# A streaming encoder layer on 8 cores: projections and attention put in one pass, newest tokens first, with a running maximum

## The chip, the cores and the metric

The kernel runs on all 8 cores of one Trainium2 chip, as one program; the cores exchange nothing. The metric is the device time in microseconds of the slowest core. A core has TensorE (PE), VectorE (DVE), ScalarE (ACT), GpSimd (POOL) and SyncE (SP), whose queue issues nearly all of this kernel's transfers.

## What is computed

One layer of a streaming encoder: width 1024, a prompt of 2048 tokens and 8 running streams with 16 new tokens each. Cut to what matters:

```python
def attend(q, k, v, bias, valid):
    s = jnp.einsum('bqhd,bkhd->bhqk', q, k).astype(jnp.float32) * SCALE + bias
    s = jnp.where(valid, s, -jnp.inf)
    p = jax.nn.softmax(s, axis=-1)
    return jnp.einsum('bhqk,bkhd->bqhd', p.astype(v.dtype), v)
...
    h = rmsnorm(x, norm_mix_pre)
    qa, ka, va, logf, qb, kb, vb = project_in(h, w_in, b_forget)
    oa = fox_fn(qa, ka, va, logf)
    ob = band_fn(qb, kb, vb)
    oa = rmsnorm(oa.reshape(oa.shape[:-2] + (WIDTH_A,)), gain_out_a)
    ob = rmsnorm(ob.reshape(ob.shape[:-2] + (WIDTH_B,)), gain_out_b)
    mix = jnp.concatenate([oa, ob], axis=-1) @ w_out
    x = x + rmsnorm(mix, norm_mix_post)
    hf = rmsnorm(x, norm_ffn_pre)
```

A SwiGLU block follows. There are 8 heads of 64 in group A ("fox": causal over all tokens, its bias is the difference of running sums of log forget gates) and 8 in group B ("band": the own chunk of 64 and the 8 before it, with a learned bias by distance). The reference computes in float32.

## The kernel before

Each core owns 256 query tokens of the prompt and one stream of 16 tokens. It projects keys and values of group A for all 2048 tokens (those past its own are masked, so that all cores do the same work), of group B for the last 768, and queries for its own. Float32 accuracy comes from splitting each operand into a high and a low half in the fp32r format, and three products (high*high, high*low, low*high) for each of 8 slices of the 1024 inputs: 24 matmuls for one unit of 128 outputs or tokens (`three`, `L72` to `L79`). ScalarE makes a high half, VectorE the low one by a subtraction.

The program has three parts, one behind the other.

`front` (from `L123`) makes the projections in blocks of 512 tokens, oldest first, in the order of `front_tiles`. Tiles of ka and vb are 512 columns wide, those of q 272 (256 own tokens and the 16 of the stream). ScalarE squares x (`L493`), splits x and the weights (`L514`, `L526`) and evicts value tiles; VectorE evicts the others (`L643`) and sums the squares. The forget gates are worked out once, on 2048 tokens, with one Exp and one Ln. All keys, values and queries go out to memory and come back.

`attend` (from `L912`) works off a list of jobs: 8 fox jobs (4 pairs of heads, 2 blocks of 128 queries, 15 or 16 tiles of 128 keys in 4 groups), 8 band jobs (5 tiles in 2 groups) and 2 for the stream with its cache. `attend_order` puts the scores of the job two ahead beside the turns of the present one. A group passes through: score (TensorE, `L1262`; `L1268` adds the causal mask), biased (VectorE, `L1558`: adds the bias, writes the negated sum and its running minimum in one instruction), after the last group of the job one Exp over the whole row on ScalarE (`L1410`), turn (transposes, `L1311`), a copy of the turned tile from PSUM (`L1421` ScalarE, `L1569` VectorE), values (`L1347`). At the end of the job the output is turned once (`L1362`) and scaled. A job of the whole row needs one maximum and one turned output. k and q pieces are split in between (`L1397` high, `L1471` low). The bias rows of fox, 1 MB for a pair, are broadcast from memory (`load_bias`).

`tail` (from `L1680`) makes the output projection, the norms and the SwiGLU; the change leaves it nearly as it is.

Within each engine the order is the program's own; waits on semaphores join them. TensorE works its queue strictly in order, so that a piece of attention that is not ready holds up all behind it.

## Time and profile before

| | us |
|---|---|
| median of 3 runs (lowest, highest) | 757.79 (757.49, 758.36) |
| profiled execution | 756.6 |
| its span on core 3, the slowest | 754.9 |
| spans of the 8 cores | 743.4 to 754.9 |
| PE busy | 676.3 (90%) |
| DVE busy | 379.3 (50%) |
| ACT busy | 312.4 (41%) |
| POOL busy | 25.3 (3%) |
| DMA queue of SP and ACT | 45.0% of 16 engines' span |

The profile is one execution, taken on the slowest core. Its span runs from the first to the last instruction; the device time has 1.7 us around it. The granted clock of TensorE is given in shares of full speed. A busy time of PE is the sum of what its instructions cover, and is no peak rate. The profile's strip of 40 slices shows PE at 90% or more in slices 2 to 14, mostly between 60% and 90% in slices 18 to 28, and at 90% or more from there on, but for the last.

### The profile page before, as it was taken

To read this page: it belongs to the slowest core of one execution; us is meant where nothing else is said; L and a number is where in the kernel's file an instruction comes from. 1 tells how busy PE (TensorE), PEld (TensorE's weight loads), DVE (VectorE), ACT (ScalarE), POOL (GpSimd) and SP (SyncE) were. 2 spreads that over 40 slices of the span, in tenths; PEclk is the share of its full clock that TensorE was granted. 3 is DMA by queue.
4 is the path that set the end of the run, shared out by engine and by line. 5 is a ranking of instruction groups with operands and counts; after the bars stand their busy time and mean duration, and the time that the engine had idled before them with its cause. 6 is when DMAs were issued, how large, how long until landed. Compare 5 with 4: busy or idle time off the path is not lost. (4 is left out here: it accounts for less than half of the span.)

```text
span 754.9 us, 14189 instructions; the slowest of 8 cores (743.4 to 754.9 us)
## 1 busy us (share of the span) xinstructions
PE 676.3 (90%) x5897; PEld 624.9 (83%) x5897; DVE 379.3 (50%) x772; ACT 312.4 (41%) x532; POOL 25.3 (3%) x50
## 2 busy tenths in 40 slices
PE   4999999999999989966889887669799999999993
PEld 3999898999999988645667765569699999999993
DVE  3590543512126235164867565466767556656323
ACT  5453225111123111245567664576454444444410
POOL 1100000000000000010011000010000000000000
PEclk9999999999999999987899998879799999999997
DMA  9711433412227314488297561466226555546201
GB/s 266 238 71 56 140 69 115 141 65 71 71 75 226 106 50 116 149 231 253 65 230 160 163 192 50 139 228 223 72 97 223 206 184 170 210 154 230 77 2 59
DMA packets 48280, 106.42 MB, mean 141 GB/s; under 512 B 9680, under 2 KB 27872, under 8 KB 41792
## 3 DMA queue, kind: packets, MB, share of 16 engines
q1 hardware_dynamic: 48216, 105.51, 45.0%
q8 instruction: 47, 0.77, 0.4%
q14 instruction: 17, 0.14, 0.1%
HBM read 90.95 MB, written 14.54 MB: 140 GB/s over the span
## 5 line engine op out<-in xcount | busy, mean ns | idle before, releaser
L76 PE MATMUL frt_pp<-frt_xh,kept_split 128*128 128x264 f32 (+3 forms) x352 | 109.3, 311 | 11.6 <-DVE frt_xl L651 11.2
L78 PE MATMUL frt_pp<-frt_xh,frt_wk_lo 128*128 128x264 f32 (+3 forms) x352 | 108.3, 308 | 0.0
L77 PE MATMUL frt_pp<-frt_xl,kept_split 128*128 128x264 f32 (+3 forms) x352 | 107.7, 306 | 0.0
L1847 PE MATMUL tail_pg<-tail_hh,tail_wh 128*128 128x272 f32 x352 | 103.1, 293 | 2.3 <-DVE tail_hl L2026 2.3
L1848 PE MATMUL tail_pg<-tail_hl,tail_wh 128*128 128x272 f32 x352 | 102.4, 291 | 0.0
L1849 PE MATMUL tail_pg<-tail_hh,tail_wl 128*128 128x272 f32 x352 | 102.3, 290 | 0.0
L76 PE MATMUL frt_pp<-frt_wv_hi,frt_xh 128*128 128x260 f32 (+3 forms) x328 | 99.6, 304 | 1.9 <-DVE frt_wv_lo L657 1.9
L77 PE MATMUL frt_pp<-frt_wv_lo,frt_xh 128*128 128x260 f32 (+3 forms) x328 | 98.9, 301 | 0.0
L78 PE MATMUL frt_pp<-frt_wv_hi,frt_xl 128*128 128x260 f32 (+3 forms) x328 | 98.8, 301 | 0.0
L76 PEld LDWEIGHTS frt_pp<-frt_xh,kept_split 128*128 128x128 f32 x352 | 67.3, 191 | 14.7 <-issue 11.1
L643 DVE SCALAR_TENSOR_TENSOR kept_more<-frt_pp,frt_rrow 128x512 f32<-128x512 f32 (+3 forms) x32 | 19.1, 598 | 101.9 <-PE frt_pp L78 101.6
L77 PEld LDWEIGHTS frt_pp<-frt_xl,kept_split 128*128 128x128 f32 x352 | 67.4, 192 | 2.8
L78 PEld LDWEIGHTS frt_pp<-frt_xh,frt_wk_lo 128*128 128x128 f32 x352 | 67.4, 191 | 2.7
L1847 PEld LDWEIGHTS tail_pg<-tail_hh,tail_wh 128*128 128x128 f32 x352 | 67.2, 191 | 2.6 <-issue 2.4
L1970 DVE TENSOR_TENSOR tail_wl<-kept_rows,tail_wh 128x2048 fp32r<-128x2048 f32 (+1 forms) x20 | 49.8, 2491 | 35.6 <-ACT tail_wh L1906 35.6
L1848 PEld LDWEIGHTS tail_pg<-tail_hl,tail_wh 128*128 128x128 f32 x352 | 67.3, 191 | 0.0
L1849 PEld LDWEIGHTS tail_pg<-tail_hh,tail_wl 128*128 128x128 f32 x352 | 67.1, 191 | 0.0
L76 PEld LDWEIGHTS frt_pp<-frt_wv_hi,frt_xh 128*128 128x128 f32 (+1 forms) x328 | 59.5, 181 | 5.8 <-issue 2.2
L78 PEld LDWEIGHTS frt_pp<-frt_wv_hi,frt_xl 128*128 128x128 f32 (+1 forms) x328 | 59.5, 181 | 3.6
L77 PEld LDWEIGHTS frt_pp<-frt_wv_lo,frt_xh 128*128 128x128 f32 (+1 forms) x328 | 59.4, 181 | 3.7
L1421 ACT ACTIVATE att_pts<-att_pt 128x512 f32<-128x512 f32 (+3 forms) x77 | 37.4, 521 | 58.9 <-PE att_pt L1311 57.9
L1311 PE MATMUL att_pt<-kept_eye,att_sx 64*128 64x64 f32 x656 | 33.5, 243 | 28.4 <-DVE att_pts L1569 11.5
(229 smaller groups left out, 1312.7 us busy)
## 6 DMA issues: line engine op xcount, KB each, us to landing
kept_rows<-in_w_gu SPq DMA_DIRECT2D x15, 1024.0 KB, 5.3
kept_raw<-in_w_slab SPq DMA_DIRECT2D x24, 512.0 KB, 4.8
kept_rows<-mid_neg_c SPq DMA_DIRECT2D x8, 1024.0 KB, 11.5
kept_rows<-in_x_ctx SPq DMA_DIRECT2D x7, 1024.0 KB, 9.5
kept_raw<-in_w_gu SPq DMA_DIRECT2D x7, 1024.0 KB, 5.0
kept_rows<-in_w_dn SPq DMA_DIRECT2D x5, 1408.0 KB, 7.3
kept_raw<-in_w_dn SPq DMA_DIRECT2D x3, 1408.0 KB, 6.8
out_va<-kept_more SPq DMA_DIRECT2D x16, 256.0 KB, 2.1
```

The source lines that it names most:

```text
L76: nc.tensor.matmul(out, a_hi(k), b_hi(k), start=(k == 0), stop=False, skip_group_check=True)
L77: nc.tensor.matmul(out, a_hi(k), b_lo(k), start=False, stop=False, skip_group_check=True)
L78: last = nc.tensor.matmul(out, a_lo(k), b_hi(k), start=False, stop=(k == kk - 1), skip_group_check=True)
L643: nc.vector.scalar_tensor_tensor(so[e % NSO][:, 0:halves * w].rearrange("p (h w) -> p h w", h=halves), pp[e % NPP][:, 0:halves, 0:w], SCAL ...
L1311: last = nc.tensor.transpose(pt[x][:, to:to + 64], sx[n % NSX][r, e, c:c + P], eye[r, r])
L1421: nc.scalar.activation(pts[G % NPT][:, :, 0:k, 64 * x:64 * x + 64], pt[x][:].rearrange("p (e j q) -> p e j q", e=2, q=64)[:, :, 0:k, :], A ...
L1847: nc.tensor.matmul(out, h_w[:, a, k, :], hh[:, k, :], start=(k == 0), stop=False, skip_group_check=True)
L1848: nc.tensor.matmul(out, h_w[:, a, k, :], hl[:, k, :], start=False, stop=False, skip_group_check=True)
L1849: last = nc.tensor.matmul(out, l_wt[:, a, k, :], hh[:, k, :], start=False, stop=(k == KD - 1), skip_group_check=True)
L1970: nc.vector.tensor_tensor(split(q)[1][:, 0:cols], raw[q % NR][:, 0:cols], f32(split(q)[0][:, 0:cols]), ALU.subtract).then_inc(s_wl, 1)
```

## The change

`trunk` takes the place of `front` and `attend`. It has two phases, both written as a list of slots; each slot has a fill (projection units, 24 matmuls each, or half of one), perhaps one round of attention, and perhaps events of the stream job.

Phase one (60 units) makes all queries, group B whole, and the keys and values of group A for the newest tokens and the stream. The two stream jobs stand in it as `EVENTS` beside units. Phase two has the other 40 units, tokens newest first, and 48 rounds of attention. A round is one pair of heads, one block of 128 queries and up to 4 key tiles: 16 of band (3 or 2 tiles, in 16 slots of half a unit) and 32 of fox (a quarter of the keys each). A pair's 128 by 128 output is kept in SBUF; each round shifts the maximum, scales the output by the exponential of the shift (alpha) and adds its own. So each round has its own turned output: 48 in place of 16. Two rounds form a set, four for band; the k and q of a set are loaded and split for it (20 sets in place of 8 pairs).

In a slot TensorE's order is: values of the round two back, turn of the round one back, score of its own round, turned output of the round two back, fill. The last three rounds have no fill.

Moved to POOL: the sums of squares (`reduce`), the scaling of x by its gain (`gain_up`, one instruction over 2048 columns), the forget gates' arithmetic (11 steps for each of 8 chunks), and, new, the shift of the maximum and the running sums. ScalarE makes all copies of turned tiles and all alphas; its Exp and Ln of the gates come 8 times, each with reloads of its function table. All projection tiles are at most 272 columns wide.

```diff
-def front_tiles():
-    out = []
-    for b in range(NBLK):
-        out += [("ka", b, m) for m in range(GW // P)]
-        out += [("va", b, i) for i in range(BLK // P + (b == NBLK - 1))]
-    out += [("q", 0, m) for m in range(2 * GW // P)]
-    out += [("kb", h, m) for m in range(GW // P) for h in range(2)]
-    out += [("vb", 0, i) for i in range(-(-TB // P))]
-    return out
-def attend_order():
-def value_order(order):
...
+def phase_one():
+    out = [[("q", 0)], [("q", 1), ("tot", 0), ("tot", 1)], [("q", 2)], [("q", 3), ("spr", 0), ("spr", 1)]]
+    out += [[("q", m)] for m in range(4, 8)]
...
+    units = [("va", i, h) for i in (16, 14, 15, 12, 13, 10, 11) for h in (1, 0)]
+    units += [("kb", m, n) for m in range(CH) for n in EARLY]
+    units += [("vb", i, h) for h in range(2) for i in (16, 10, 11, 12, 13, 14, 15)]
+    units += [("ka", m, n) for n in EARLY for m in range(CH)]
+    for u in units:
...
+def phase_two():
+    out = []
+    for n in (4, 5, 6):
+        a, b = tiles_of(n)
+        units = [("va", a, 1), ("va", b, 1), ("va", a, 0), ("va", b, 0)] + [("ka", m, n) for m in range(CH)]
+        small = {3: [("tot", n + 1)], 4: [("lft", n)], 5: [("spr", n + 1)]}
+        if n == 6:
...
+def rounds_of(k):
+    if k < 4:
+        return [(k, i, g) for i in range(2) for g in range(2)]
+    return [(k, i, 0) for i in range(2)]
...
+def round_tiles(r):
+    k, i, g = r
+    kind, p, b = set_of(k)
+    qt = OWN0 // P + i
+    if kind == "band":
+        return [qt - 2, qt - 1, qt] if g == 0 else [qt - 4, qt - 3]
+    first = 12 - 4 * b
...
+        if 2 <= u < 10:
+            slots.append(Slot(first, band.pop(0)))
+            slots.append(Slot(second, band.pop(0)))
+        else:
+            slots.append(Slot(first + second, work.get(u)))
...
+    for n in (4, 5, 6):
+        u0 = 8 * (n - 4)
+        at(UNIT_SLOT[u0 + 1], ("sq", n + 1))
+        at(UNIT_SLOT[u0 + 2], ("gn", n + 1))
+        at(UNIT_SLOT[u0 + 3], ("fgt", n - 1))
+        at(UNIT_SLOT[u0 + 4], ("dg", n + 1), ("xh", n + 1, 0))
+        at(UNIT_SLOT[u0 + 5], ("xh", n + 1, 1))
+        at(UNIT_SLOT[u0 + 6], ("rows", n - 1))
...
+        f = 2 + 2 * k
+        at(UNIT_SLOT[f - 1], ("k", k), ("qs", k), ("near", k))
...
+        early = UNIT_SLOT[f - 3] if f >= 3 else P2 - 2
+        if k < 16:
+            at(early, ("k", k))
+        at(early, ("q", k))
+        at(UNIT_SLOT[f - 2] if k < 4 or k >= 16 else UNIT_SLOT[f - 1], ("bias", k))
+        at(UNIT_SLOT[f - 1] if k < 4 else UNIT_SLOT[f], ("v", k))
...
+                def gain_up(n):
...
+                    step(s_gn, nc.gpsimd.tensor_tensor(x, x, gain[:, :, None].to_broadcast([P, KD, WID[n]]), ALU.mult))
+                def shift(x):
...
+                    a, b = state(r)[0], before_state(r)
+                    pool.wait_ge(s_bi, 2 * x + 2)
+                    if FOLLOW[x] >= 2:
+                        pool.wait_ge(s_al, FOLLOW[x] - 1)
+                def add_sums(x):
...
+                        return
+                    pool.wait_ge(s_al, FOLLOW[x] + 1)
+                    step(s_ls, nc.gpsimd.tensor_tensor(lsum[:, y, :], lsum[:, y, :], alpha[:, FOLLOW[x] % 2, :], ALU.mult))
+                def values(x):
...
+                    pe.wait_ge(s_cp, 2 * x + 2)
+                    if x == 0:
+                        pe.wait_ge(t_ev, 2)
+                    else:
+                        pe.wait_ge(s_up, x)
...
+                for s in range(NSLOT + 2):
+                    for x in rounds_in(s - 2):
+                        values(x)
+                    for x in rounds_in(s - 1):
+                        turn(x)
+                    for x in rounds_in(s):
+                        score(x)
+                    for x in rounds_in(s - 2):
+                        turn_out(x)
+                    if s < NSLOT:
+                        for ev in SLOTS[s].events:
+                            stream_event(ev)
+                        for e, half in SLOTS[s].fill:
+                            if ENTS[e][0] in SMALL:
+                                small(e)
+                            else:
+                                product(e, half)
+                def exps(x, e):
...
+                    act.wait_ge(s_bi, 2 * x + e + 1)
+                    if e == 0 and x >= 4:
+                        act.wait_ge(s_ls, ls_upto(x - 4))
+                    nc.scalar.activation(sx[x % 2][:, e, :w], sx[x % 2][:, e, :w], ACT.Exp, bias=nmv[:, a, e:e + 1], scale=-1.0,
+                                         accum_out=sums[:, a, e:e + 1]).then_inc(s_ex, 1)
+                def alphas(x):
...
+                    act.wait_ge(s_dn, FOLLOW[x] + 1)
+                    if FOLLOW[x] >= 2:
+                        act.wait_ge(s_ls, ls_upto(x - 1))
+                        act.wait_ge(s_up, x - 1)
+                    nc.scalar.activation(alpha[:, FOLLOW[x] % 2, :], dnm[:, FOLLOW[x] % 2, :], ACT.Exp).then_inc(s_al, 1)
+                for s in range(NSLOT + 1):
+                    for x in rounds_in(s - 1):
+                        copies(x)
+                        alphas(x)
+                    for e in EVICT_SLOT.get(s, ()):
+                        if not by_dve(ENTS[e]):
+                            evict(e)
+                    for x in rounds_in(s):
+                        for e in range(2):
+                            exps(x, e)
+                def biased(x):
...
+                    for e in range(2):
+                        if is_first(r):
+                            start = 3.0e38
+                        else:
+                            start = nmv[:, before_state(r), e:e + 1]
+                        nc.vector.tensor_tensor_reduce(sx[x % 2][:, e, 0:w], S[e][:, :w], bb[u][:, e, c0:c0 + w], -1.0, start,
+                                                       ALU.add, ALU.min,
+                                                       nmv[:, a, e:e + 1]).then_inc(s_bi, 1)
+                def update(x):
...
+                    dve.wait_ge(s_al, FOLLOW[x] + 1)
+                    f = FOLLOW[x] % 2
+                    for e in range(2):
+                        c = slice(64 * e, 64 * e + 64)
+                        last = nc.vector.scalar_tensor_tensor(mine_o[:, c], mine_o[:, c], alpha[:, f, e:e + 1], po[:, P + 64 * e:P + 64 * e + 64],
+                                                              ALU.mult, ALU.add)
...
+                for s in range(NSLOT + 2):
+                    for e in EVICT_SLOT.get(s, ()):
+                        if by_dve(ENTS[e]):
+                            evict(e)
+                    for x in rounds_in(s - 2):
+                        outward(x)
+                    for x in rounds_in(s):
+                        biased(x)
+                    for x in rounds_in(s - 2):
+                        update(x)
...
-        front(nc, t, keep, neg_c, kept)
-        attend(nc, t, keep, neg_c, kept)
+        trunk(nc, t, keep, neg_c, kept)
```

**How the queues change.** First TensorE, a steady fox stretch (att_s, trk_s scores; att_pt, trk_pt turned tiles; att_po, trk_po outputs; trk_pp projections). Before:

```order
L1262 MATMUL att_s<-att_kh,att_qh 128x512 [waits att_biased]
L1262 MATMUL att_s<-att_kh,att_qh 128x512
L1262 MATMUL att_s<-att_kl,att_qh 128x512 x2
L1262 MATMUL att_s<-att_kh,att_ql 128x512 x2
L1311 MATMUL att_pt<-kept_eye,att_sx 128x64 [waits att_copied_dve,att_copied_act]
L1311 MATMUL att_pt<-kept_eye,att_sx 128x64 x15
...
L1362 MATMUL att_po<-kept_eye,att_ot 64x128 [waits att_o_out]
L1362 MATMUL att_po<-kept_eye,att_ot 64x128
L1347 MATMUL att_po<-att_pts,att_vv 64x128 [waits att_copied_dve,att_copied_act]
L1347 MATMUL att_po<-att_pts,att_vv 64x128 x7
```
Now:

```order
L1259 MATMUL trk_po<-kept_plain,kept_raw 64x128 [waits trk_v1,trk_o_updated,trk_copied]
L1259 MATMUL trk_po<-kept_plain,kept_raw 64x128 x7
L1276 MATMUL trk_pt<-kept_eye,kept_plain 128x64 [waits trk_exp,trk_copied]
L1276 MATMUL trk_pt<-kept_eye,kept_plain 128x64 x7
...
L1304 MATMUL trk_s<-kept_pool,kept_q_high 128x512 [waits trk_biased,trk_k_low,trk_q_low]
L1304 MATMUL trk_s<-kept_pool,kept_q_high 128x512 x3
L1304 MATMUL trk_s<-kept_pool,kept_q_low 128x512 x2
L1323 MATMUL trk_po<-kept_eye,trk_ot 64x128 [waits trk_o_out]
L1323 MATMUL trk_po<-kept_eye,trk_ot 64x128
L1152 MATMUL trk_pp<-kept_pool,kept_split 128x256 [waits trk_x_low,trk_w_low,trk_evicted_act]
L1152 MATMUL trk_pp<-kept_pool,kept_split 128x256
```
The score of the next job stood between turns; a score now follows the values and the turn of its slot, waits for biased of the round before and, at a set's start, for its k and q, and the fill stands behind all of it.

Second ScalarE in odd slots of fox, where trk_forget are the gates. Before, a stretch of fox:

```order
L1410 ACTIVATE att_sx,att_sums<-att_sx,att_nm 128x2048 [waits att_biased]
L1421 ACTIVATE att_pts<-att_pt 128x8x64 [waits att_pv,att_turned] x3
L1410 ACTIVATE att_sx,att_sums<-att_sx,att_nm 128x2048 [waits att_biased]
L1421 ACTIVATE att_pts<-att_pt 128x8x64 [waits att_pv,att_turned]
L1397 ACTIVATE att_qh<-kept_raw 128x256 [waits att_scores,kept_piece3]
L1421 ACTIVATE att_pts<-att_pt 128x8x64 [waits att_pv,att_turned] x2
L1410 ACTIVATE att_sx,att_sums<-att_sx,att_nm 128x1920 [waits att_biased]
L1397 ACTIVATE att_kh<-kept_raw 128x512 [waits att_scores,kept_piece4]
```
Now, the end of one slot and the start of the next:

```order
L1466 ACTIVATE kept_plain,trk_sums<-kept_plain,trk_nmv 128x512 [waits trk_l_updated,trk_biased]
L1466 ACTIVATE kept_plain,trk_sums<-kept_plain,trk_nmv 128x512 [waits trk_biased]
L1428 ACTIVATE trk_forget<-trk_forget 128x16 [waits trk_forget_pool,trk_tile]
L1430 ACT_TABLE_LOAD
L1430 ACTIVATE trk_forget<-trk_forget 128x16 [waits trk_forget_pool]
L1485 ACTIVATE kept_plain<-trk_pt 128x8x64 [waits trk_pv,trk_turned]
L1485 ACTIVATE kept_plain<-trk_pt 128x8x64
L1477 ACT_TABLE_LOAD [waits trk_o_updated,trk_l_updated]
L1477 ACTIVATE trk_misc<-trk_misc 128x2 [waits trk_nm_step]
...
L1421 ACTIVATE kept_more<-trk_pp,trk_rcol 128x260 [waits kept_stored1]
```
and, after the exps of the next odd slot:

```order
L1466 ACTIVATE kept_plain,trk_sums<-kept_plain,trk_nmv 128x512 [waits trk_l_updated,trk_biased]
L1441 ACTIVATE kept_pool<-kept_raw 128x512 [waits trk_scores,trk_k_raw1]
L1449 ACTIVATE kept_pool<-kept_rows 128x256 [waits trk_scores,trk_q_raw]
```
One Exp of a whole row stood per head; now come two of 512 columns in each slot, with the tables' reloads, and the copies of the next slot stand behind the gates' work and the k and q of the next set.

Third VectorE at the stream's constants. Before, within the rounds of attention:

```order
L1493 TENSOR_TENSOR att_mine<-att_mine,kept_raw 128x128
L1495 TENSOR_TENSOR att_mine<-att_mine,kept_raw 128x128
L1558 ISA att_sx,att_nm<-att_s,kept_rows,att_nm 128x512 [waits att_biased,att_scores]
...
L1500 MEMSET kept_raw 128x512
L1501 MEMSET kept_rows 128x128
...
L1558 ISA att_sx,att_nm<-att_s,kept_rows,att_nm 128x512 [waits att_biased,att_scores]
```
Now, ahead of the evictions (`L1631`) of keys in phase one:

```order
L1690 MEMSET kept_rows 128x512
L1691 MEMSET kept_rows 128x128
...
L1697 COPY kept_rows<-kept_rows 64x4x16 [waits trk_stream_q0]
...
L1697 COPY kept_rows<-kept_rows 64x4x16 [waits trk_stream_q1]
...
L1631 SCALAR_TENSOR_TENSOR kept_more<-trk_pp,trk_rrow 128x272 [waits kept_stored2,trk_evicted_act,trk_tile]
...
L1715 ISA kept_rows,trk_nmv<-trk_s,kept_o 128x512 [waits trk_stream_late,trk_stream_table0,trk_stream_scores]
```
and TensorE there:

```order
L1152 MATMUL trk_pp<-kept_pool 128x256
L1204 MATMUL trk_s<-kept_plain,kept_rows 32x512 [waits trk_evicted_act,trk_stream_queries,trk_evicted_dve,trk_stream_keys0]
L1204 MATMUL trk_s<-kept_plain,kept_rows 32x512 x3
L1152 MATMUL trk_pp<-kept_pool,kept_split 128x256 [waits trk_x_low,trk_w_low,trk_evicted_act]
```
The constants, and the queries laid out by `L1697`, moved from the middle of attention to the keys' evictions of phase one, and the stream's first score waits for them ahead of the next unit.

## Rows read from the trace of the kernel before

**Rows 1.** Stretches of core 3: us; PE, PEld, DVE, ACT, POOL busy; PEclk; DMA share; GB/s.
```profile
0.00:11.20 11.20, 0.04 (x1) 0.07 (x1) 1.90 (x3) 3.63 (x6) 3.30 (x15) 1.00 0.83 211
11.20:320.00 308.80, 305.92 (x2149) 283.84 (x2149) 119.54 (x187) 93.00 (x173) 8.02 (x9) 1.00 0.37 116
320.00:349.00 29.00, 17.43 (x154) 13.06 (x156) 18.10 (x51) 14.21 (x18) 3.55 (x12) 0.76 0.86 233
349.00:416.00 67.00, 54.66 (x825) 44.81 (x821) 47.62 (x135) 42.63 (x66) 4.83 (x5) 0.92 0.68 163
416.00:495.00 79.00, 60.35 (x957) 48.04 (x954) 42.43 (x157) 47.53 (x116) 0.00 (x0) 0.89 0.49 149
```

**Rows 2.** Timeline of PE, end of attention: start, duration, engine, line, tiles.
```profile
494.45 0.69 PE L1362 MATMUL att_po<-kept_eye,att_ot 128*64 128x128 f32 x4 [0.39 <-DVE att_ot L1587]
```

**Rows 3.** Timeline of PE, a steady fox stretch.
```profile
...
402.36 0.47 PE L1262 MATMUL att_s<-att_kh,att_qh 64*128 64x512 f32 x2
...
403.14 0.33 PE L1268 MATMUL att_s<-kept_above,kept_below 64*128 64x128 f32 x4
403.38 0.71 PE L1311 MATMUL att_pt<-kept_eye,att_sx 64*128 64x64 f32 x16
...
406.68 0.71 PE L1311 MATMUL att_pt<-kept_eye,att_sx 64*128 64x64 f32 x16
407.20 0.47 PE L1262 MATMUL att_s<-att_kh,att_qh 64*128 64x512 f32 x2
...
409.65 0.44 PE L1362 MATMUL att_po<-kept_eye,att_ot 128*64 128x128 f32 x4
409.92 1.92 PE L1347 MATMUL att_po<-att_pts,att_vv 128*64 128x128 f32 x32
411.77 0.34 PE L1311 MATMUL att_pt<-kept_eye,att_sx 64*128 64x64 f32 x4
```

**Rows 4.** Timeline of PE: first and last product of two runs without a gap.
```profile
20.50 0.28 PE L78 MATMUL frt_pp<-frt_xh,frt_wk_lo 128*128 128x256 f32 x1
...
25.83 0.28 PE L78 MATMUL frt_pp<-frt_xh,frt_wk_lo 128*128 128x256 f32 x1
...
84.64 0.39 PE L77 MATMUL frt_pp<-frt_xl,kept_split 128*128 128x512 f32 x1
...
91.59 0.40 PE L77 MATMUL frt_pp<-frt_xl,kept_split 128*128 128x512 f32 x1
```

**Rows 5.** Waits of PE from 320 to 500 us: total, times, longest.
```profile
PE att_pt L1311 <- DVE att_pts L1569: 11.5, 5, 3.8
PE att_pt L1311 <- ACT att_pts L1421: 5.5, 6, 1.6
```

**Rows 6.** ScalarE by line and shape: busy, mean ns of one, idle before.
```profile
L493 ACT ACTIVATE kept_rows<-kept_rows 128x2048 f32<-128x2048 f32 x8 | 15.3, 1911 | 0.4 <-PE frt_ptot L387 0.4
L1421 ACT ACTIVATE att_pts<-att_pt 128x512 f32<-128x512 f32 x42 | 23.6, 595 | 27.1 <-PE att_pt L1311 26.8
L1397 ACT ACTIVATE att_kh<-kept_raw 128x512 fp32r<-128x512 f32 x8 | 5.0, 630 | 4.3 <-DMA kept_raw<-out_ka 4.3
```

**Rows 7.** VectorE by line and shape, the same columns.
```profile
L1558 DVE CUSTOM_DVE_ANT_0 att_sx<-att_s,kept_rows,att_nm 128x512 f32<-128x512 f32 x48 | 33.9, 746 | 1.3 <-PE att_s L1262 0.5 <-PE att_s L1268 0.2 <-issue 0.2
```

**Rows 8.** GpSimd by line and shape, the same columns.
```profile
L1200 POOL COPY att_brel<-att_far 128x3072 f32<-128x3072 f32 x1 | 2.7, 2747 | 64.2 <-DMA att_far<-in_rel_bias 64.2
L1191 POOL TENSOR_SCALAR_AFFINE_SELECT kept_raw<-kept_raw 128x512 f32<-128x512 f32 x1 | 0.7, 664 | 0.1
```

**Rows 9.** Timeline of ScalarE at the first exp of attention.
```profile
...
330.80 1.28 ACT L1410 ACT_TABLE_LOAD   x1
332.10 1.90 ACT L1410 ACTIVATE att_sx<-att_sx,att_nm 128x1920 f32<-128x1920 f32 x1
```

**Rows 10.** DMA issues: KB each, median us to landing.
```profile
kept_rows<-mid_neg_c SPq DMA_DIRECT2D x8, 1024.0 KB, 11.5
kept_rows<-in_x_ctx SPq DMA_DIRECT2D x7, 1024.0 KB, 9.5
```

2672 lines of the change are left out of this document (1402 added, 1270 removed).

## Prediction

> **What bounds the kernel now.** I read the stretches of core 3 first. PE is busy for 305.9 of the 308.8 us of the projections, at full granted clock [rows 1]: they are TensorE's own time. Attention is not. It begins at 320 us, and its last matmul ends at 494.45 + 0.69 = 495.1 us [rows 2], so it takes 175.1 us, in which PE is busy 17.4, 54.7 and 60.4 us in three stretches and the granted clock is 0.76, 0.92 and 0.89 [rows 1]. The worst stretch is the start, with 17.4 busy of 29 us and the DMA engines at 86%: the pieces of k, q, v and the bias come in while nothing else can run. The waits of PE name copies of turned tiles, 11.5 us behind VectorE and 5.5 behind ScalarE [rows 5].
>
> How much matmul is in attention? The steady stretch prices a full round of fox [rows 3]: score 403.14 - 402.36 = 0.78, turn 407.20 - 406.68 = 0.52, values (411.77 - 409.92)/2 = 0.93, and the turned output 409.92 - 409.65 = 0.27 us; a diagonal mask adds 403.38 - 403.14 = 0.24. All rounds come to about 100 us (worked out below, less 32 of the turned outputs), the streams' matmuls I take at 10: 110 of 175. **65 us are what a perfect cover could give.** The question is how much of it the new order keeps.
>
> **The sum, part by part, to the end of attention.** The rest, 754.9 - 495.1 = 259.8 us, I leave as it is: the output's turn and the norms still stand behind the last round, and the weights that are now loaded at the tail's start are needed well after it.
>
> *Start.* The first product stands at 11.2 us [rows 1]. Now x comes in quarters, split as they land. The bounds are 8 and 11.2; I take 10.5.
>
> *Projections.* In a run of 256-column products the pitch is (25.83 - 20.50)/45 = 0.1184 us, in one of 512 columns (91.59 - 84.64)/30 = 0.2317 [rows 4]. By columns, 272 cost 0.1258 and 260 cost 0.1203. With 24 products to a unit: 16 x 24 x 0.1258 + 34 x 24 x 0.1203 + 50 x 24 x 0.1184 = 48.3 + 98.2 + 142.1 = 288.6 us. The cut of wide tiles into two costs 24 x 0.005 = 0.12 us a pair, under 3 us in all, and is in this sum. The 26 small entries (sums, spreads, gates) I put at 0.4 each: 11 us.
>
> *Rounds.* Fox: 28 of 4 tiles at 2.50, 4 of 3 tiles at 1.94, 8 masks at 0.24: 79.7 us. Band: 16 rounds of 2.5 tiles on the mean, with a mask row over all columns: 1.85 each by the same rows scaled by tiles, 29.6 us. Together 109. The 32 more turned outputs are 8.6 us of it, and they are certain. Streams 10, as before.
>
> *Seams.* At 48 changes between attention and fill I take 0.1 us each: 5.
>
> *Waits in phase one.* (a) The second to eleventh weights: their splitting stands behind that of x, their loads behind the stores of the first queries on SP. Nothing in the trace shows that order. Bounds 2 and 12 (all that PE waits ahead of its first product now is 11.2); I take 8, since each unit lasts 3 us and several are short of work at once. (b) The stream's first score is in the queue after three units of kb. It waits for POOL (a gates' chunk, 3.5 us by my estimate, then 12 dependent small steps at 0.4, below the 0.66 of an affine select of 512 columns [rows 8]) and then 15 small instructions of VectorE, 4 us: ready some 12.4 us after kb begins, while PE is there at 5.6. That is 6.8, and 1.7 for products that run at the lower level behind a gap: 8.5, between 0 and 13. A gap does bring that level here: in the stretch with the most gaps the granted clock is 0.76 of 2.4 GHz [rows 1], so part of it at 1.2.
>
> *Start of attention in phase two.* The squares of the next x tile stand on ScalarE ahead of the first set's k and q. That tile is issued at the start of phase two and lands 9.5 us later [rows 10], and the squares take 1.9 [rows 6]. PE has two units, 5.7 us, to cover 9.5 + 1.9 + two splits and their low halves (2): 7.8 us open.
>
> *Band slots.* Half a unit is 1.42 us, a round 1.85: 3.3 us in a slot. The score of a slot waits for biased of the one before, which stands on VectorE behind the turned-out copy and ahead of the update; each slot also needs two copies and two exps of ScalarE. I take 0.45 us short in each of 16, 1.1 more at the four changes of set, and 5.6 for the gates, the squares and the halves of x that ScalarE does among them: 17. Bounds 4 and 30.
>
> *Fox slots.* A slot is 2.50 + 2.84 + 0.1 = 5.45 us. In it ScalarE has two copies of 0.6 [rows 6], an alpha, an eviction of values and two exps (as wide as a copy, with the sum's readout some 0.8 each). The copies can begin at 1.5 us, when the turn ends; the exps follow biased, two of 0.75 [rows 7], which follow the score; I find the exps done at 5.3. In an odd slot the next set's k (0.63 [rows 6]) and q are split then, VectorE makes the low halves, and they are ready at 6.9 to 7.1. The next score stands in PE's queue at 5.45 + 0.93 + 0.52 = 6.9. **The margin is zero.** In nine odd slots ScalarE has something ahead of k and q: squares, 1.9 us, three times; a half of x, 1.0 to 2.0, three times; the gates' Exp, table load and Ln three times. The table load is 1.28 us, and the next instruction begins 0.02 us behind it [rows 9], so the gates cost 1.95. Each comes out as a wait of PE: 9 x 2, and 2 for lesser ones: 20, between 0 and 30.
>
> The Trainium skill (ScalarE: Activation LUTs, What ACT_TABLE_LOAD costs) puts the same 1283 ns on the load, and 1.38 us for a drain with it. The trace shows no such gap at the load quoted; with it, ten loads in phase two would make the sum 14 us longer.
>
> *Last rounds.* Three rounds have no fill and wait on their own chain of score, biased, exp, turn, copy, values, turned output: I take 11 us beyond their matmuls (bounds 6 and 16).
>
> Sum: 10.5 + 288.6 + 11 + 109 + 10 + 5 + 8 + 8.5 + 7.8 + 17 + 20 + 11 = 506.4 us. With the rest of 259.8 the span is 766.2, with the 1.7 us around it 767.9; say **767**, against 756.6 for the profiled execution. The median of the runs shown is 1.2 higher than that execution, which is less than I can tell, so 767 stands for both. So the 65 us are eaten by turned outputs (8.6), seams (5), and waits: the cover of attention is there, but the work that ScalarE and VectorE do for it is not off the path. The kernel breaks even when the start of attention, the band and the fox slots, 44.8 us together, come to 34.
>
> **The rivals.**
>
> *R1, the cover holds (faster).* ScalarE's lists may run ahead of what I find: an eviction or an alpha may be done before the turn, and then k and q are ready in time. For it: ScalarE is busy 42.6 of 67 us in the fox stretch and DVE 47.6 [rows 1], under 5.45 us in a slot even with more work. Against it: the split stands behind the exps by the order of the rows, not by its load. It takes off 20 for fox, 13 of band's 17, and the seams: 767 - 38 = 729.
>
> *R2, POOL becomes the bound (slower).* POOL is nearly idle now. It gets two-operand work of 2048 columns and 1792 more for each x tile in phase two, and the shift of the maximum, for which alpha, the update, and two slots on the values wait, stands behind it on its queue. The trace has no such instruction of this width. By a copy of 3072 in 2.75 us the scaling takes 1.8, by two affine selects of 512 in 0.66 it takes 5.3 [rows 8], and the sums 1.6 or 4.6; nearer the copy I have counted both as hidden. At the upper end a tile costs 5.3 + 4.6 - 3.6 = 6.3 us more, four tiles 25: 767 + 25 = 792. The Trainium skill (GPSIMD Engine Reference, 3.1 Elementwise) measures 4497 ns for a two-operand add of 2048 columns where VectorE takes 2293, and would leave it to VectorE. By its figure, an estimate, the four tiles would cost some 19 us. No run here shows it yet.
>
> *R3, the bias comes late (slower).* Each fox set loads its bias one slot ahead. 1 MB of it takes 11.5 us to land now [rows 10], with its fellows in flight; 512 KB issued under other loads may take 6 to 9, and 7.9 are there (a slot of 5.45, and the 2.5 to the end of the score). 0 to 3 us in each of 12 sets, 1.5 on the mean: 785.
>
> That the change does not overlap as it says can be left out: TensorE's queue has 24 products behind each round of fox.
>
> **How the numbers follow.** My forecast has a chance of 0.42, R1 0.36, R2 0.14, R3 0.08. A measurement of this kernel can tell about 0.2%, 1.5 us, from no change. Within the forecast's own range, 750 to 782, 0.05 lies at faster and 0.05 within 0.2%: 0.32 slower. Faster 0.36 + 0.05 = 0.41, same 0.05, slower 0.32 + 0.14 + 0.08 = 0.54. The range is to hold 8 in 10: down to R1's 728, with its better half left out, and up to 792, with the worse half of R2 left out.
>
> **What would show it.** Right: PE's pitch at 0.118 to 0.126; end of attention near 505; turned outputs 48 times; waits of the score for the low halves of k or q in odd slots, near 2 us and beside squares, gates and halves of x; a wait near 7 us at the stream's first score and one near 8 before the first round. R1: waits of PE in phase two under 15 us in all. R2: POOL's scaling over 4 us and waits of values for the update. R3: biased waiting for the bias' DMA. The forecast is wrong if attention ends before 495, or if the projections alone (units times pitch) differ by over 3 us from 288.6.

## The result and the profile after

The changed kernel takes 835.95 us (median of 4 runs, 827.83 to 852.13), the kernel before 758.08. The ratio is 1.0964, with a 95% interval from 1.088 to 1.1048: about 10% slower. The profiled execution took 827.8 us, 71 more than that of before. In some runs of these kernels the cores of one die were disturbed; the ratios leave those out, and where too few were left for one, the single times are given. I had said 767, with a range up to 792. The direction was right; the time lies far outside the range.

From the page of the changed kernel (its span is 826.1 us, on core 3); the second line is the granted clock in 40 slices, in tenths:

```profile
PE 712.8 (86%) x6361; PEld 654.0 (79%) x6361; DVE 390.3 (47%) x858; ACT 369.0 (45%) x753; POOL 149.5 (18%) x295
PEclk9979878899998899899899999975989999999997
```

PE is busy 37 us longer than before for the same products, POOL is busy 149.5 us in place of 25.3, and the clock is below full in many slices of the first 30, where before it was full through all of the projections.

The stretches of core 3 (columns as in [rows 1]):

```profile
200.00:257.00 57.00, 56.38 (x540) 53.69 (x538) 11.87 (x25) 11.71 (x21) 9.56 (x6) 1.00 0.26 81
268.00:360.00 92.00, 81.13 (x838) 68.03 (x840) 44.77 (x151) 52.89 (x147) 33.44 (x72) 0.90 0.32 85
490.00:530.00 40.00, 39.92 (x435) 34.24 (x434) 21.45 (x68) 21.76 (x59) 3.90 (x19) 1.00 0.63 136
530.00:568.00 38.00, 30.26 (x319) 23.10 (x317) 21.49 (x78) 23.72 (x69) 3.42 (x17) 0.75 0.23 53
```

The first product stands at 15.2 us, not at 11.2 [rows 1]. The stretch from 200 to 257 is what all of phase one was meant to be: 56.4 of 57 us busy at full clock. Then PE does nothing up to 268, ahead of the first round. From 490 to 530 the slots run as planned, with no wait and at full clock. The last stretch of attention (530 to 568) has a clock of 0.75. The rest of the program, from the end of the last matmul of attention at 567.7, takes 258.4 us, as forecast (259.8).

Waits of PE over the whole span: total, times, longest.

```profile
PE trk_s L1304 <- DVE kept_q_low L1739: 27.6, 8, 11.2
PE trk_pp L1152 <- DVE kept_pool L1599: 15.2, 1, 15.2
PE trk_s L1204 <- DVEq L1698: 11.5, 1, 11.5
PE trk_pp L1152 <- DVE kept_pool L1854: 6.9, 1, 6.9
PE trk_s L1204 <- DMA kept_plain<-in_cache_ak: 5.2, 1, 5.2
PE trk_s L1304 <- DVE kept_pool L1739: 5.1, 5, 2.9
```

To set the sum beside the forecast I took PE's timeline up to the end of attention: the time from one start to the next goes to the first of the two instructions, less the idle time that the timeline marks.

| term | forecast | changed kernel | before, the same way |
|---|---|---|---|
| up to the first product | 10.5 | 15.2 | 11.2 |
| products | 288.6 | 319.4 | 290.8 |
| small entries | 11 | 10.3 | 15.4 |
| rounds, with the seams ahead of each | 114 | 137.0 | 122.0 |
| streams | 10 | 11.0 | 11.1 |
| waits of PE, behind the first product | 72.3 | 74.8 | 44.6 |
| to the end of attention | 506.4 | 567.7 | 495.1 |

The waits came to nearly what I had forecast. **What I had not counted is what TensorE's own instructions cost**: 31 us more in the products and 23 in the rounds. Set beside the kernel before, not the forecast, attention ends 72.6 us later: 30 of it are waits, 29 products, 15 rounds, 4 the start, and the small entries take 5 less. Two things are in what TensorE's instructions cost more, and the timeline shows both. First, the level of the clock behind a wait. Around the stream's first score, where PE had waited 11.48 us (start, duration, line):

```profile
123.82 1.93 PE L1204 MATMUL trk_s<-kept_plain,kept_rows 128*32 128x512 f32 x8 [11.48 <-DVEq L1698]
...
126.28 0.41 PE L1152 MATMUL trk_pp<-kept_pool 128*128 128x256 f32 x1
126.49 0.63 PE L1152 MATMUL trk_pp<-kept_pool,kept_split 128*128 128x256 f32 x2
...
129.21 0.28 PE L1152 MATMUL trk_pp<-kept_pool 128*128 128x256 f32 x1
129.33 0.40 PE L1152 MATMUL trk_pp<-kept_pool,kept_split 128*128 128x256 f32 x2
```

From 126.28 to 126.49 is 0.21 us for a product of 256 columns, from 129.21 to 129.33 it is 0.12. The granted clock from 123 to 130 us is 0.58. Such stretches stand behind most long waits: 213 products run near 0.21 us, 45 us in all, where the full pitch would have taken half: 22.6 us. The last rounds run at that level too, some 5 us more. I had counted 1.7 us, for one place.

Second, the mixed slot at full clock. One slot of fox without any wait:

```profile
503.88 1.09 PE L1259 MATMUL trk_po<-kept_plain,kept_raw 128*64 128x128 f32 x16
504.90 0.72 PE L1276 MATMUL trk_pt<-kept_eye,kept_plain 64*128 64x64 f32 x16
505.43 0.93 PE L1304 MATMUL trk_s<-kept_pool 64*128 64x512 f32 x6
506.29 0.44 PE L1323 MATMUL trk_po<-kept_eye,trk_ot 128*64 128x128 f32 x4
506.66 0.50 PE L1152 MATMUL trk_pp<-kept_pool,kept_split 128*128 128x256 f32 x2
...
509.78 1.09 PE L1259 MATMUL trk_po<-kept_plain,kept_raw 128*64 128x128 f32 x16
```

Values 1.02, turn 0.53, score 0.86, turned output 0.37, fill 3.12 us: 5.90. I had 0.93, 0.52, 0.78, 0.27 and 2.84 from stretches of like instructions [rows 3, 4], and 0.1 for a seam: 5.44. Each change of kind costs its own few hundredths to tenths, five times a slot: 0.46 us in 32 slots, and some 0.35 by the same steps in 16 shorter ones, 20 us in all.

The waits for k and q are longer than ScalarE's list explains. In an odd slot of fox, ScalarE, GpSimd and VectorE together, and the score that waits:

```profile
393.73 1.90 ACT L1353 ACTIVATE kept_rows<-kept_rows 128x2048 f32<-128x2048 f32 x1
395.53 0.62 ACT L1441 ACTIVATE kept_pool<-kept_raw 128x512 fp32r<-128x512 f32 x1
395.76 2.35 POOL L975 TENSOR_TENSOR kept_rows<-kept_rows 128x1024 f32<-128x1024 f32 x1 [5.96 <-ACT kept_rows L1353]
396.06 0.39 ACT L1449 ACTIVATE kept_q_high<-kept_rows 128x256 fp32r<-128x256 f32 x1
396.18 2.47 DVE L1735 TENSOR_TENSOR kept_pool<-kept_raw,kept_pool 128x512 fp32r<-128x512 f32 x1 [3.10 <-ACT kept_pool L1441]
398.18 1.59 POOL L976 TENSOR_TENSOR kept_rows<-kept_rows 128x512 f32<-128x512 f32 x1
398.57 1.48 DVE L1739 TENSOR_TENSOR kept_q_low<-kept_rows,kept_q_high 128x256 fp32r<-128x256 f32 x1
400.11 1.22 PE L1304 MATMUL trk_s<-kept_pool,kept_q_high 64*128 64x512 f32 x4 [3.69 <-DVE kept_q_low L1739]
```

ScalarE is done with both at 396.45. But VectorE's subtraction for k takes 2.47 us where one of this shape took 0.73 before, and that for q 1.48 us. Each ends 0.3 to 0.5 us behind the addition that GpSimd had begun ahead of it (395.76 + 2.35 = 398.11 and 398.18 + 1.59 = 399.77). That is a collision of two engines which the kernel before never had, as its GpSimd was idle. By the Trainium skill (SBUF — State Buffer, Who interferes with whom) a VectorE instruction with two inputs in SBUF contends with a GpSimd instruction that reads SBUF, as the two share a pair of ports under an exclusive lock. The trace agrees for the wide additions: of 16 subtractions for k, the four that began during GpSimd's additions of 1024 columns took 2.47 to 2.53 us, the others 0.68 to 0.96 (0.95 and 0.96 for 768 columns, 0.68 or 0.69 for 512).

GpSimd's own costs, by line and shape:

```profile
L1008 POOL TENSOR_TENSOR trk_forget<-trk_forget,trk_misc 128x16 f32<-128x16 f32 x7 | 20.5, 2932 | 0.5
L975 POOL TENSOR_TENSOR kept_rows<-kept_rows 128x1024 f32<-128x1024 f32 x8 | 19.0, 2369 | 146.2 <-issue 137.3 <-ACT kept_rows L1353 8.9
L985 POOL TENSOR_TENSOR kept_rows<-kept_rows,trk_misc 128x2048 f32<-128x2048 f32 x5 | 18.4, 3678 | 0.4
```

The power over 16 columns (`L1008`, -1 as exponent) takes 2.9 us and stands in the chain of each gates' chunk.

One more wait is in this trace, on VectorE. The first biased of a fox set often waits for the set's bias rows, which SP issues one slot ahead (512 KB, 6.6 us to landing in the middle):

```profile
DVE kept_plain L1776 <- DMA kept_rows<-mid_neg_c: 22.2, 9, 4.6
```

Of that only some 2 us reach PE here: its waits of 1.49 us at 388.98 and 0.76 at 478.41 for the output kept in SBUF stand right behind such waits. In the trace of the change run once more it is 34 us on VectorE, and five waits of PE behind it come to 10.5 us.

### The profile page after: what moved, and what is told of

It is laid out like the page before. It is cut to its first block and busy times, and to the rows that moved or that the text cites. A ratio compares the mean times of both kernels' runs of the same rounds, so it can differ in the third digit from the quotient of the medians.

```text
span 826.1 us, 16286 instructions; the slowest of 8 cores (814.6 to 826.1 us)
## 1 busy us (share of the span) xinstructions
PE 712.8 (86%) x6361; PEld 654.0 (79%) x6361; DVE 390.3 (47%) x858; ACT 369.0 (45%) x753; POOL 149.5 (18%) x295
## 5 line engine op out<-in xcount | busy, mean ns | idle before, releaser
L1152 PE MATMUL trk_pp<-kept_pool 128*128 128x260 f32 (+4 forms) x1328 | 262.6, 297 | 10.2 <-DVE kept_pool L1854 6.9
L1152 PEld LDWEIGHTS trk_pp<-kept_pool 128*128 128x128 f32 (+1 forms) x1328 | 204.4, 195 | 17.6 <-issue 11.1
L1152 PE MATMUL trk_pp<-kept_pool,kept_split 128*128 128x256 f32 (+1 forms) x800 | 156.4, 296 | 16.0 <-DVE kept_pool L1599 15.2
L1152 PEld LDWEIGHTS trk_pp<-kept_pool,kept_split 128*128 128x128 f32 x800 | 128.9, 197 | 24.7 <-issue 23.0
L2082 PE MATMUL tail_pg<-kept_pool 128*128 128x272 f32 x352 | 102.1, 290 | 2.7 <-DVE kept_pool L2261 2.7
L2083 PE MATMUL tail_pg<-kept_pool 128*128 128x272 f32 x352 | 102.6, 291 | 0.0
L2084 PE MATMUL tail_pg<-kept_pool 128*128 128x272 f32 x352 | 102.1, 290 | 0.0
L1466 ACT ACTIVATE kept_plain<-kept_plain,trk_nmv 128x512 f32<-128x512 f32 (+2 forms) x96 | 62.6, 654 | 54.8 <-DVE trk_nmv L1776 54.6
L1485 ACT ACTIVATE kept_plain<-trk_pt 128x512 f32<-128x512 f32 (+2 forms) x96 | 46.0, 531 | 64.2 <-PE trk_pt L1276 64.1
L2082 PEld LDWEIGHTS tail_pg<-kept_pool 128*128 128x128 f32 x352 | 67.3, 191 | 3.1 <-issue 2.4
L2083 PEld LDWEIGHTS tail_pg<-kept_pool 128*128 128x128 f32 x352 | 67.0, 190 | 0.0
L2084 PEld LDWEIGHTS tail_pg<-kept_pool 128*128 128x128 f32 x352 | 66.9, 190 | 0.0
L2205 DVE TENSOR_TENSOR kept_pool<-kept_rows,kept_pool 128x2048 fp32r<-128x2048 f32 (+1 forms) x20 | 49.7, 2491 | 34.3 <-ACT kept_pool L2141 34.3
L1259 PE MATMUL trk_po<-kept_plain,kept_raw 128*64 128x128 f32 x656 | 49.2, 291 | 9.7 <-issue 3.9
L2119 PE MATMUL tail_pg<-kept_pool 128*128 128x272 f32 x176 | 50.5, 287 | 0.0
L1631 DVE SCALAR_TENSOR_TENSOR kept_more<-trk_pp,trk_rrow 128x256 f32<-128x256 f32 (+1 forms) x50 | 21.1, 427 | 48.4 <-PE trk_pp L1152 45.1
```

The lines of the kernel that those rows point to most:

```text
L1152: last = nc.tensor.matmul(out[0:r, 0:w], a(k), b(k), start=(k == 0 and y == 0), stop=(k == KD - 1 and y == 2), skip_group_check=True)
L1259: last = nc.tensor.matmul(po[c, 0:P], vv[k % 2][:, key_col(r, kt) // P, c], pts[x % 2][:, e, j, :], start=(j == 0), stop=(j == len(tiles) ...
L1466: nc.scalar.activation(sx[x % 2][:, e, :w], sx[x % 2][:, e, :w], ACT.Exp, bias=nmv[:, a, e:e + 1], scale=-1.0, accum_out=sums[:, a, e:e + ...
L1485: nc.scalar.activation(pts[x % 2][:, :, 0:w, 64 * y:64 * y + 64], pt[y][:].rearrange("p (e j q) -> p e j q", e=2, q=64)[:, :, 0:w, :], ACT ...
L2082: nc.tensor.matmul(out, h_w[:, a, k, :], hh[:, k, :], start=(k == 0), stop=False, skip_group_check=True)
L2083: nc.tensor.matmul(out, h_w[:, a, k, :], hl[:, k, :], start=False, stop=False, skip_group_check=True)
```

## The experiments

Theories: **(C)** GpSimd's wide additions hold VectorE up; **(O)** ScalarE's order (squares, gates, halves of x ahead of k and q) makes the waits; **(L)** there is too much on ScalarE and VectorE in these slots, and waits only move; **(K)** TensorE's lower level comes from its own waits. Ratios are to the kernel before, beside which each ran.

**The change once more.**

> The change once more, word for word, on the chip of the next two runs, as their measure. Expected 828 to 836 us in runs that nothing disturbs.

Measured: 829.3 us, ratio 1.0955 (1.0906 to 1.1005). This is the measure for the others.

**k and q first.**

```diff
 TASKS = make_tasks()
+for _s in TASKS:
+    TASKS[_s].sort(key=lambda task: task[0] not in ("k", "qs"))
```

> The change as it is, but in each slot the next set's k and q are split ahead of the slot's other tasks (squares, gates, halves of x). Order theory: PE's 32.7 us of waits for the low halves of k and q come from ScalarE's tasks ahead of them, so they fall to under 8 us, and the time by 25 us or more, with some 5 of it from products behind gaps that ran at the lower level. Load theory (ScalarE and VectorE have simply too much in these slots): the waits move to other instructions, the time falls by under 8 us.

Measured: 819.8 and 827.8 us. The waits of the score fell from 32.7 to 1.2 us, as (O) has it, but others came in their place. PE's waits:

```profile
PE trk_pt L1278 <- ACT kept_plain L1468: 11.7, 1, 11.7
PE trk_po L1261 <- DVE kept_o L1799: 10.1, 4, 3.9
```

The first turn now waits 11.7 us, since the squares of the tile still on its way stand ahead of the first exp; values wait for the update on VectorE. The sum of PE's marked waits, up to the end of attention, fell only from 90.0 to 86.6 us. (O) names the wait rightly, but not its price; that waits move, as (L) says, is nearer. Why they do is taken up with the run that has both edits.

**The wide additions left out** (the sums hold an eighth of the squares).

```diff
-                    step(s_rd, nc.gpsimd.tensor_tensor(sq[:, 0:4, 0:w], sq[:, 0:4, 0:w], sq[:, 4:8, 0:w], ALU.add))
-                    step(s_rd, nc.gpsimd.tensor_tensor(sq[:, 0:2, 0:w], sq[:, 0:2, 0:w], sq[:, 2:4, 0:w], ALU.add))
```

> The change, but the two wide additions of the sums of squares on GpSimd (1024 and 512 columns, two operands) are left out, so that only an eighth part enters each sum; all else, the order too, stays. Collision theory: VectorE's two-operand subtractions for k and q (2.5 and 1.5 us beside those additions, where 0.73 and 0.42 were read before) are held up by them; they fall to under 1 and 0.5 us, and the time falls by 8 to 18 us. Order theory alone: VectorE's times there stay, the time falls by under 4 us (the first sums of phase one, 2.2 us of PE's wait).

Measured: 807.2 us, ratio 1.064 (1.0598 to 1.0683), 24 us less than the change. VectorE by line and shape, first the change, then this kernel (two lines less ahead, so `L1735` is `L1733`):

```profile
L1735 DVE TENSOR_TENSOR kept_pool<-kept_raw,kept_pool 128x512 fp32r<-128x512 f32 x12 | 13.6, 1135 | 21.0 <-ACT kept_pool L1441 20.8
L1739 DVE TENSOR_TENSOR kept_q_low<-kept_rows,kept_q_high 128x256 fp32r<-128x256 f32 x10 | 8.4, 844 | 1.0 <-ACT kept_q_high L1449 1.0
```

```profile
L1733 DVE TENSOR_TENSOR kept_pool<-kept_raw,kept_pool 128x512 fp32r<-128x512 f32 x12 | 8.8, 730 | 21.0 <-ACT kept_pool L1439 20.9
L1737 DVE TENSOR_TENSOR kept_q_low<-kept_rows,kept_q_high 128x256 fp32r<-128x256 f32 x10 | 4.6, 460 | 1.0 <-ACT kept_q_high L1447 1.0
```

The subtractions are back at 0.73 and 0.46 us in the mean. (C) holds, and its price is above what I had expected (8 to 18 us). Of the 24 us up to the end of attention 11 are marked waits and 13 are TensorE's own time, 8 of it in the products and 5 in the rounds: waits that vanish take low stretches with them.

**Copies in their place** (one operand; the sums hold a part of the squares).

```diff
+                    step(s_rd, nc.gpsimd.tensor_copy(sq[:, 0:4, 0:w], sq[:, 4:8, 0:w]))
+                    step(s_rd, nc.gpsimd.tensor_copy(sq[:, 0:2, 0:w], sq[:, 2:4, 0:w]))
```

> The change, but the two wide additions of squares on GpSimd are copies of the same width, so one operand in place of two, and the sums hold only a part of the squares. If GpSimd holds VectorE up only with two operands: VectorE's subtractions for k and q are back at 0.7 and 0.42 us at the most, and the time is near that with the additions left out, 807 us (803 to 813). If any wide instruction of GpSimd does it: some of those subtractions still take over 1 us, for as long as a copy lasts, and the time lies at 815 or more.

Measured: ratio 1.0766 (1.0659 to 1.0873), 813 to 825 us. GpSimd's copy, the subtraction beside it, and one with no copy beside it (from the trace of a run of 836.4 us, outside the times named; the same 1.15 and 0.69 us come back at every set):

```profile
387.60 1.04 POOL L975 COPY kept_rows<-kept_rows 128x1024 f32<-128x1024 f32 x1 [6.89 <-ACT kept_rows L1353]
388.03 1.15 DVE L1735 TENSOR_TENSOR kept_pool<-kept_raw,kept_pool 128x512 fp32r<-128x512 f32 x1 [3.10 <-ACT kept_pool L1441]
...
404.37 0.69 DVE L1735 TENSOR_TENSOR kept_pool<-kept_raw,kept_pool 128x512 fp32r<-128x512 f32 x1 [3.96 <-ACT kept_pool L1441]
```

The subtraction takes 0.69 us without a copy and 1.15 beside one that ends 0.61 us behind its start. So one operand is enough on GpSimd's side; a shorter instruction costs less.

**Both: k and q first, additions left out.**

```diff
+    TASKS[_s].sort(key=lambda task: task[0] not in ("k", "qs"))
...
-                    step(s_rd, nc.gpsimd.tensor_tensor(sq[:, 0:4, 0:w], sq[:, 0:4, 0:w], sq[:, 4:8, 0:w], ALU.add))
-                    step(s_rd, nc.gpsimd.tensor_tensor(sq[:, 0:2, 0:w], sq[:, 0:2, 0:w], sq[:, 2:4, 0:w], ALU.add))
```

> The change with both: k and q split ahead of the slot's other tasks, and the two wide additions left out (the sums hold an eighth of the squares). If the order on ScalarE still costs once the collision is gone, PE's waits for k and q fall from 23 to under 4 us and the time from 807 to 790 to 798. If the order only moves the waits, as it did with the additions in place, the waits for values and turns take their place and the time is within 5 us of 807.

Measured: ratio 1.0637 (1.0542 to 1.0732), the same as without the reordering. PE's waits:

```profile
PE trk_po L1259 <- DVE kept_o L1803: 15.9, 5, 4.8
PE trk_po L1323 <- DVE trk_ot L1786: 7.0, 9, 3.2
PE trk_pt L1276 <- ACT kept_plain L1466: 6.3, 1, 6.3
```

With the collision gone, the order still only moves waits, from k and q to the update, the turned output and the first turn. But the largest group is no matter of load on ScalarE or VectorE. VectorE's waits for the bias, and the stretch with the longest of them:

```profile
DVE kept_plain L1776 <- DMA kept_rows<-mid_neg_c: 42.0, 12, 7.1
449.37 0.75 DVE L1776 CUSTOM_DVE_ANT_0 kept_plain<-trk_s,kept_rows,trk_nmv 128x512 f32<-128x512 f32 x1 [7.12 <-DMA kept_rows<-mid_neg_c]
450.71 0.47 DVE L1803 SCALAR_TENSOR_TENSOR kept_o<-kept_o,trk_misc,trk_po 128x64 f32<-128x64 f32 x2
451.33 1.55 PE L1259 MATMUL trk_po<-kept_plain,kept_raw 128*64 128x128 f32 x12 [4.81 <-DVE kept_o L1803]
```

Biased waits for the bias rows, the update stands behind biased on VectorE, and the values stand behind the update. All five waits in the line for `L1803` above, 15.9 us, have this form. VectorE waited 21.7 us for the bias with the additions left out alone, and 42.0 with k and q first as well. So once the score is early, the bias is late: that is R3 of the prediction. No run issued the bias sooner, so what it costs in time is not shown, and (L) as a matter of load is not shown either.

**The sums on TensorE**, nothing left out.

```diff
-                        if what == "sq":
-                            reduce(task[1])
-                        elif what == "gn":
+                        if what == "gn":
...
+                            for k in range(KD if n != 1 else 0):
+                                last = nc.tensor.matmul(out[0:r, 2 * j:2 * j + 2], sq[:, k, j * P:j * P + r], ones[:, 0:2], start=(k == 0),
+                                                        stop=(k == KD - 1), skip_group_check=True)
```

> The change, but the sums of squares of the prompt's tiles are made by TensorE, 8 accumulated matmuls over each block of 128 tokens in place of GpSimd's three additions and one matmul. By the 0.107 us of such a matmul now, 14 more for each of 16 blocks add 24 us of TensorE at the most (112 matmuls a half, so 12 if a matmul behind its like costs half of that). Leaving out two of the additions saved 24. Collision theory: VectorE's subtractions for k and q are at 0.7 and 0.42 us, the waits for them fall from 33 to 23, and the time lies at 815 to 830. If the subtractions stay at 2.5 and 1.5 us, the theory falls.

Measured: 835.9 us, in the one run that is left to compare. The score's waits fell from 32.7 to 16.5 us; the subtractions take 0.69 and 0.42. But the totals, `L1167` in the change and `L1166` here (a float32 matmul is two records):

```profile
L1167 PE MATMUL trk_pp<-trk_ones,trk_red 128*128 128x2 f32 x32 | 4.1, 233 | 2.2 <-POOL trk_red L977 2.2
```

```profile
L1166 PE MATMUL trk_pp<-trk_ones,kept_rows 128*128 128x2 f32 x256 | 30.9, 256 | 0.0
```

The 128 matmuls take 0.24 us each, the small entries 36.6 us in place of 10.3. TensorE pays what the waits give back.

**The stream's constants early.**

```diff
+    on(("va", 11, 1), ("consts_pool",))
...
-                        elif what == "consts":
+                        elif what == "consts_pool":
                             consts()
```

> The change, but GpSimd makes the stream's constants two units earlier, ahead of the gates' chunk; VectorE's part stays. If GpSimd's chain (pow of 2.9 us and the small steps) is what the stream's first score waits for, its 11.5 us fall to under 3 and the time by 11 to 15 us: more than the wait, as the products behind it no longer run at the lower clock. If only the wait itself counts: 8 to 10 us. If the queries' load or VectorE is the bound: under 4 us.

Measured: 827.6 us, ratio 1.0912 (1.0859 to 1.0966): not to be told from the change. The 11.5 us for the queries are gone, but the stream's keys, loaded behind stores and other loads on SP, are late as they were, and now for longer:

```profile
PE trk_s L1205 <- DMA kept_plain<-in_cache_ak: 11.6, 2, 8.6
```

This wait had hidden another one.

**The first weights first.**

```diff
+                w_high(0)
                 act.wait_ge(l_g, 16)
                 squares(1)
                 x_high(1)
-                w_high(0)
                 x_high(0)
```

and the same for the low halves on VectorE.

> The change, but at the start ScalarE and VectorE split the first weights ahead of the stream's tokens, so that ScalarE's first table load no longer waits for a transfer. If that order is what delays the first product (15.2 us): it comes at 12 to 13 us, and the time falls by 2 to 3 us. If x's quarters are the bound: no change of the 15.2.

Measured: ratio 1.0956 (1.0866 to 1.1045). The first product came at 12.0 us, 3.2 earlier. The end of attention, 566.1 us against 567.7 (on two different cores), shows 1.6 us of it; the wait for the later weights is 1.0 longer, 7.9 in place of 6.9.

**All four edits** (again only an eighth of the squares).

> The change with all four edits: k and q first, the wide additions left out, the stream's constants made early, the first weights first. If the parts add up: 836 less 24 (additions), 10 (order), 8 (constants) and 2 (start): 792, between 782 and 800. It stays above the kernel before (758), because the longer rounds of mixed slots, some 20 us, the turned outputs, and the low level behind the waits that are left are none of the four.

Measured: 797.8 us, ratio 1.0497 (1.0438 to 1.0556). PE's marked waits are 69.8 us, start included, and the low level costs the products 12.8. It is 34 us below the change, while the additions alone gave 24. The other 10 us come from edits that alone gave nothing which the intervals show; as each interval is some 4 to 7 us wide to either side, small gains that simply add up are as possible as gains that need each other.

**The three fixes that leave nothing out** (sums on TensorE, constants early, weights first).

> The change with the sums on TensorE, the stream's constants made early and the first weights first: nothing is left out of the computation. If the parts add up: sums_on_tensor less 8 less 2, 805 to 820 us. It stays above the kernel before, since TensorE's own time in projections and attention, 474 us against 439 before, is touched only where it ran at the lower level.

Measured: 831.6 us, ratio 1.096 (1.092 to 1.0999). The nearest to the kernel before, all four edits, is 5% above it.

**Each turned output twice.**

```diff
                     pe.wait_ge(s_ot, x + 1)
-                    for e in range(2):
...
+                    for _ in range(2):
+                        for e in range(2):
```

> The change, but each round's turned output is made twice (two matmuls more in each of 48 rounds, 96 in all). By the price that I forecast with, 0.27 us a turned output, the time rises by 13 us. If it costs what it takes in the mixed slots of the change, 0.37 us, it rises by 18. Were it hidden behind the waits, under 5.

Measured: ratio 1.107 (1.1002 to 1.1138), 9 us above the change, less than the 13 or 18 that I expected. The turned outputs went from 19.4 to 29.4 us, 0.21 for each second one, while the first, behind the score, costs 0.37 in the slot above. So, by difference, some 0.15 us of a turned output is the change of kind: the seam, not the matmul.

**The waits filled.** TensorE makes 90 products that nothing reads ahead of two long waits.

```diff
+                            for _ in range(90):
+                                nc.tensor.matmul(S[1][:, 0:256], wk_hi[:, 0, 0:P], wk_hi[:, 0, 0:256], start=True, stop=True, skip_group_check=True)
```

> The change, but TensorE makes 90 products of 256 columns that nothing reads (10.7 us at full pitch) where it would stand idle: ahead of the wait of the stream's first score (11.5 us) and of the first round's score (11.2 us). The sum of what is computed is the same. Clock theory: the products behind a wait run at half pitch because TensorE stood idle. Then the low stretches behind these two (12 and 14 products at 0.21 us) are gone, and what is computed ends no later: the time falls by 1 to 3 us, or stays. If the low level comes from something else (transfers, the other cores), the stretches stay where they are, and the time is the same or longer by up to 4 us.

Measured: 822.4 and 829.8 us. The stretches behind the two waits, first of the change, then of this kernel:

```profile
123.00:130.00 7.00, 6.18 (x32) 4.55 (x33) 2.26 (x9) 0.00 (x0) 0.22 (x1) 0.58 0.36 88
268.00:275.00 7.00, 6.96 (x52) 6.21 (x52) 1.94 (x8) 3.07 (x9) 2.06 (x7) 0.70 0.27 75
```

```profile
126.00:135.00 9.00, 9.00 (x75) 7.99 (x74) 4.84 (x13) 1.33 (x2) 0.00 (x0) 1.00 0.61 183
266.00:275.00 9.00, 8.89 (x96) 7.55 (x96) 3.48 (x14) 5.71 (x18) 4.56 (x6) 1.00 0.18 43
```

The granted clock is 1.00 where it was 0.58 and 0.70, and the first products behind run at 0.12 us. (K) holds at both places. The 90 products last a little longer than the first wait, so the stream's score begins at 126.69 us, not at 123.82. A gain in time is not shown by these runs.

## Why the prediction was wrong

*What bounds the kernel* held for phase one, which is TensorE's own. The slack of attention was read too large: [rows 1] adds up to 132.5 us of busy PE out of 175.1, so 42.6 us were there to cover, and not the 65 that follow from 110 us of matmuls.

*The start* missed by 4.7 us. ScalarE's first table load stands behind the wait for the stream's tokens, and the first weights behind that.

*Projections*: the pitch at full clock held. The step that failed is the term for the lower level: I put 1.7 us on one place and nothing on the others, though the stretch with the most gaps had 0.76 of the clock [rows 1]. It cost 22.6 us in products and about 5 in the last rounds. Every wait in the sum should have carried it.

*Rounds and seams*: mis-sized by 23 us, some 5 of it the lower level in the last rounds. Prices from runs of like instructions, and 0.1 us for one seam, where a slot has five changes of kind. The accounting above, on the trace of before, would have told me: 122 us of rounds, where I had priced about 100. The direction was forecast rightly, but by a sum whose two largest errors lay in TensorE's own time, so that part of it is luck.

*Waits in phase one*: 16.5 forecast, low level included, about 30 measured: 13 for the early weights, 11.5 for the constants (the power of 2.9 us was in no bound), and 5.2 for the stream's keys on SP, which I had not seen at all.

*Waits in phase two*: 55.8 forecast, 44.5 measured: 11.2 at the start, 10 in the band slots, 15 in fox, 7 in the last rounds. The size was about right and the mechanism half: squares, gates and halves of x stand ahead of k and q as said, but for squares the larger part was GpSimd holding VectorE up.

*R2* had GpSimd as the bound. Its prices were in my bounds for the scaling (3.7 us) and above them for the sums (4.9, upper end 4.6), but the shift and the alphas did not hold the values up. I weighed a rule on GpSimd's speed, and the one that mattered was that on its collisions with VectorE. *R1* fell: the lists do not run ahead. *R3* did not fall: its sign, biased waiting for the bias' DMA, is in the trace nine times, 22.2 us. In the profiled run it costs PE some 2 us and so is no large part of the miss, but 10.5 us in the repeated one, and it takes over where k and q come first.

Of the 61 us between 506.4 and 567.7, the level of the clock makes some 26 beyond the 1.7 forecast, the mixed slots 20, the start 5, the waits 4; some 6 I cannot place. The split between the first two rests on the timeline; that the level comes from the waits is shown at two places. The collision makes up 24 us of the change, by the run without the additions; part of that is in the waits and part in the low level. Why fixing the order costs the update what it gives k and q is read from the waits for the bias; it was not tested by a run. For the turned output it stays open.

## What to carry to other kernels

Price an instruction in the mix in which it will stand: a pitch from a run of like instructions is too low wherever kinds alternate. Give every forecast wait of TensorE a surcharge for what runs behind it at half level. Before work goes to an idle GpSimd, ask which VectorE instructions with two inputs in SBUF stand beside it, and expect that removing one wait will show the next: here a load of 512 KB issued one slot ahead. What an overlap can give is the span less PE's busy time, not less a sum of ideal prices.

## What the runs showed of the hardware

- One-operand copies on GpSimd hold up VectorE's subtraction too: 1.15 us in place of 0.69. The power of 2.93 us over 16 columns did not, though it has two operands: the subtraction that began during it at 414.68 us took 0.69.
- A power over 16 columns takes 2.9 us on GpSimd, nearly as long as a multiplication over 2048 (3.7).
- VectorE's biased instruction, with one input in PSUM, was not lengthened by GpSimd's multiplication over 2048 columns: the two of 384 columns that ran within it took 0.56 and 0.55 us, and the mean of all 24 of that shape is 0.554.

```profile
274.90 3.60 POOL L985 TENSOR_TENSOR kept_rows<-kept_rows,trk_misc 128x2048 f32<-128x2048 f32 x1
277.16 0.56 DVE L1776 CUSTOM_DVE_ANT_0 kept_plain<-trk_s,kept_rows 128x384 f32<-128x384 f32 x1 [0.84 <-PE trk_s L1315]
```

- A float32 matmul that makes 2 columns costs 0.24 us of TensorE, in two records.
- Products that nothing reads keep the granted clock at 1.00 across a wait of 11 us.
